# Final RMSNorm of an encoder layer with experts: which tiles are normed where in the last two experts

### What does this kernel compute?

```python
def rmsnorm(x, g):
    y = x * lax.rsqrt(jnp.mean(x * x, axis=-1, keepdims=True) + RMS_EPS)
    return y * g

def expert_choice_ffn(x, w_router, w_gate, w_up, w_down):
    ...
    gate, idx = lax.top_k(aff.T, cap)          # 128 and 64 tokens for each of 16 experts
    xe = xf[idx]
    hid = silu(xe @ w_gate[e]) * (xe @ w_up[e])
    ye = (hid @ w_down[e]) * gate
    out = zeros.at[idx].add(ye)
...
x = x + expert_choice_ffn(rmsnorm(x, norm2_g), ...)
return rmsnorm(x, final_g)
```

### What was edited?

Tiles 0 to 3 are squared and normed in expert 14, with one root there; their stores go out in the first steps of expert 15. Tiles 4 to 11 are read behind the scatter of 14, and squared and normed in steps 7 to 9 of expert 15 and behind its first down half. The rows of 14 are normed in step 8 of expert 15 and written before the stores of tiles 4 to 11. Loads and stores of the tiles are issued from the sync queue, which also issues the weight loads, instead of GpSimd. Tiles 7 to 10 reuse the buffers of tiles 0 to 3. The cut diff:

```diff
         def final_tile(t):
 
-            if t < 7:
-                return fin[:, t, :]
-            return moe_raw[(t - 7) // 2][:, D * ((t - 7) % 2):D * ((t - 7) % 2 + 1)]
+            if t < 11:
+                return fin[:, t % 7, :]
+            return moe_raw[0][:, 0:D]
+
+        norm_order = ((0, 1, 2, 3), (12, 13, 4), (5, 6, 7, 8), (14, 15, 9, 10, 11), (16, 17))
+
+        def squared(n):
+
+            order = [i for group in norm_order for i in group]
+            return order.index(n) + 1
...
+            def load_final(t):
+
+                if t == 7:
+                    sp.wait_ge(y_out, 16 * 4)
+                if t >= 4:
+                    sp.wait_ge(fss, squared(t - 4))
+                sp.dma_start(final_tile(t), acc_dram[t * P:(t + 1) * P, :]).then_inc(y_in[t % 4], 16)
+
+            def store_final(t):
+
+                sp.wait_ge(fy, t + 1)
+                sp.dma_start(y[t * P:(t + 1) * P, :], final_tile(t)).then_inc(y_out, 16)
+
+            with sp.Fori(0, LATE) as e:
                 for j in range(ECH):
                     load_moe(e, j)
+            for j in range(ECH):
+                load_moe(LATE, j)
+                if j == 5:
+
+                    sp.wait_ge(scattered, LATE + 1)
+                for t in {5: (0, 1), 6: (2,), 7: (3,)}.get(j, ()):
+                    load_final(t)
+            last = NE - 1
             for j in range(ECH - 4):
-                sp.wait_ge(w_lo_done, (NE - 1) * ECH + MOE_CHUNK + j + 1)
-                sp.dma_start(moe_raw[j % 4], w_moe[(NE - 1) * ECH + moe_src[j + 4]]).then_inc(moe_raw_in[j % 4][0], 16)
+                chunk_split(sp, last, j)
+                sp.dma_start(moe_raw[j % 4], w_moe[last * ECH + moe_src[j + 4]]).then_inc(moe_raw_in[j % 4][0], 16)
+                if j < 4:
+                    store_final(j)
+                if j == 5:
+
+                    sp.wait_ge(scattered, last + 1)
+                if j >= 5:
+                    load_final(j - 1)
+            for j in (8, 9, 10):
+                chunk_split(sp, last, j)
+                for t in ((7, 8), (9,), (10, 11))[j - 8]:
+                    load_final(t)
+
+            sp.wait_ge(fix_out, 32)
+            for t in range(4, NT):
+                store_final(t)
...
-            def load_final(t):
-                if t >= 6:
-                    pool.wait_ge(fss, t - 5 + (2 if t >= 13 else 0))
-                pool.dma_start(final_tile(t), acc_dram[t * P:(t + 1) * P, :]).then_inc(y_in[t % 6], 16)
-
-            def store_final(t):
-                pool.wait_ge(fy, t + 1)
-                if t >= 6:
-                    pool.wait_ge(y_out[t % 6], 16)
-                pool.dma_start(y[t * P:(t + 1) * P, :], final_tile(t)).then_inc(y_out[t % 6], 16)
-
-            def expert(e, loads=()):
+            def expert(e):
                 pool.wait_ge(xturn, (e + 1) * 4)
                 gather(e + 1)
-                for t, j in enumerate(loads):
-
-                    chunk_split(pool, e, j)
-                    load_final(t)
                 pool.wait_ge(cur_ready, e + 1)
                 pool.wait_ge(ys_done, e * 2 + 3)
                 pool.wait_ge(yp_done, e * 2 + 2)
                 pool.wait_ge(adds_done, e * 2 + 2)
-                for i in range(6 if loads else 0):
-                    pool.wait_ge(y_in[i], 32 if i == 0 else 16)
+                if e is LATE:
+
+                    for i in range(4):
+                        pool.wait_ge(y_in[i], 16)
...
-            for t in range(4):
-                store_final(t)
-            chunk_split(pool, last, 8)
-            load_final(7)
-            load_final(8)
-            store_final(4)
-            chunk_split(pool, last, 9)
-            load_final(9)
-            load_final(10)
-            store_final(5)
-            chunk_split(pool, last, 10)
-            load_final(11)
-            for t in range(6, NT):
-                store_final(t)
-            for i in range(6):
-                pool.wait_ge(y_out[i], 32)
-            pool.wait_ge(fixed, 2)
+            pool.wait_ge(y_out, 16 * 4)
+            pool.wait_ge(fixed, 1)
             pool.indirect_dma_start(out=y, in_=fix_s[:, :], in_offset=None, out_offset=rows_at(fi_s)
                                     ).then_inc(fix_out, 16)
+            pool.wait_ge(fixed, 2)
             pool.indirect_dma_start(out=y, in_=fix_p[:, :], in_offset=None, out_offset=rows_at(fi_p)
                                     ).then_inc(fix_out, 16)
-            pool.wait_ge(fix_out, 32)
+            pool.wait_ge(y_out, 16 * NT)
...
-            squares_at = {(NE - 2, 7): (0,), (NE - 2, 8): (1,), (NE - 2, 9): (2,), (NE - 2, 11): (3,),
-                          (NE - 1, 0): (4, 5), (NE - 1, 1): (6,), (NE - 1, 6): (12,), (NE - 1, 7): (13,),
-                          (NE - 1, 8): (7, 8), (NE - 1, 9): (9, 10)}
...
+            def final_stage(e, j):
+
+                for n in {(LATE, 6): (0,), (LATE, 7): (1,), (LATE, 8): (2, 3), (LATE + 1, 6): (12, 13),
+                          (LATE + 1, 7): (4,)}.get((e, j), ()):
+                    final_square(n)
+                if (e, j) == (LATE, 9):
+                    roots(1, small[:, 1, 0:4], small[:, 2, 0:4])
+                if (e, j) == (LATE + 1, 8):
+                    act.wait_ge(fms, 2)
+                    act.activation(small[:, 6, 0:1], small[:, 5, 0:1], ACT.Sqrt)
+                    act.activation(small[0:64, 6, 1:2], small[0:64, 5, 1:2], ACT.Sqrt)
+                    roots(2, small[:, 1, 4:5], small[:, 2, 4:5])
+                    final_square(5)
+                    final_square(6)
+                if (e, j) == (LATE + 1, 9):
+                    final_square(7)
+                    final_square(8)
+                    roots(3, small[:, 1, 5:9], small[:, 2, 5:9])
...
+                            for n in norm_order[3]:
+                                final_square(n)
+                            roots(4, small[:, 1, 9:NT], small[:, 2, 9:NT])
                         else:
-                            end_roots(1)
+                            final_square(16)
+                            roots(5, small[0:64, 5, 5:6], small[0:64, 6, 5:6])
+                            final_square(17)
...
+            def final_stage(e, j):
+
+                if (e, j) == (LATE, 8):
+                    dve.wait_ge(fss, squared(3))
+                    mean_squares(0, 4)
+                if (e, j) == (LATE, 9):
+                    roots_in(1, 0, 4)
+                if e == LATE and j >= 9:
+                    for t in ((0,), (1, 2), (3,))[j - 9]:
+                        final_norm(t)
+                if (e, j) == (LATE + 1, 7):
+                    dve.wait_ge(fss, squared(4))
+                    ts(small[:, 5, 0:1], small[:, 4, 0:1], 1.0 / D, EPS, ALU.mult, ALU.add)
+                    ts(small[0:64, 5, 1:2], small[0:64, 4, 1:2], 1.0 / D, EPS, ALU.mult, ALU.add)
+                    mean_squares(4, 5)
+                if (e, j) == (LATE + 1, 8):
+                    dve.wait_ge(frms, 2)
+                    own.step(dve.reciprocal(small[:, 7, 0:1], small[:, 6, 0:1]))
+                    own.step(dve.reciprocal(small[0:64, 7, 1:2], small[0:64, 6, 1:2]))
+                    roots_in(2, 4, 5)
+                    for rows, a, col in ((P, fix_s, 0), (64, fix_p, 1)):
+                        stt(out=a[:, :], in0=a[:, :], scalar=small[0:rows, 7, col:col + 1],
+                            in1=gain[0:rows, :], op0=ALU.mult, op1=ALU.mult).then_inc(fixed, 1)
+                    final_norm(4)
+                if (e, j) == (LATE + 1, 9):
+                    dve.wait_ge(fss, squared(8))
+                    mean_squares(5, 9)
+                    roots_in(3, 5, 9)
+                    final_norm(5)
+                    final_norm(6)
...
-                    if last and j == 2:
-                        dve.wait_ge(fss, 7)
-                        ts(small[:, 1, 0:7], small[:, 0, 0:7], 1.0 / D, EPS, ALU.mult, ALU.add).then_inc(fms, 1)
-                    if last and j == 3:
-                        dve.tensor_copy(fi_s[:, :], idx_s[:, NE - 2:NE - 1])
-                        own.link(dve.tensor_copy(fi_p[:, :], idx_p[:, NE - 2:NE - 1]))
-                        dve.wait_ge(frms, 1)
-                        own.link(dve.reciprocal(small[:, 3, 0:7], small[:, 2, 0:7]))
-                    if last and 3 <= j < 9:
-                        for t in (j - 3,) if j < 8 else (5, 6):
-                            final_norm(t)
+                    if unrolled:
+                        final_stage(e, j)
                     if j in (9, 11) and last:
                         half = (j - 9) // 2
                         for i in (0, 1) if half == 0 else (1, 0):
                             end_half(e, half, i)
                         if half == 0:
-                            dve.wait_ge(fss, 16)
+                            final_norm(7)
+                            final_norm(8)
+                            dve.wait_ge(fss, squared(11))
```

(140 more changed lines are left out.)

### Where does the old version spend its time?

How to read it: one execution, slowest core, us unless ns; L and a number is a source line. 1 busy time by engine, 2 the same in 40 slices (tenths; PEclk the granted TensorE clock), 3 DMA queues, 4 the chain that set the end, 5 groups by cost and what they waited for, 6 DMA issues and landing times. The chain is left out here.

```text
span 2151.0 us, 32511 instructions
## 1 busy us (share of the span) xinstructions
PE 1948.6 (91%) x12036; PEld 1738.0 (81%) x12036; DVE 1447.0 (67%) x2115; ACT 1084.8 (50%) x1603; POOL 571.6 (27%) x435
## 2 busy tenths in 40 slices
PE   6998897998888989988887599999999999999993
PEld 5887676787778978765776599999999999999993
DVE  2124944997762348979644677777777877787775
ACT  4233325887572143237632355555555565565573
POOL 2434335330853014354520111101100111111232
PEclk9999998999997999988888699999999999999997
DMA  5223222000003142220024477777777777777885
GB/s 189 92 90 122 79 78 79 1 1 1 17 25 127 60 186 98 75 102 1 16 94 157 137 240 242 244 248 249 253 259 246 244 261 259 245 248 262 284 291 192
DMA packets 55881, 327.78 MB, mean 152 GB/s; under 512 B 6576, under 2 KB 6704, under 8 KB 25200
## 3 DMA queue, kind: packets, MB, share of 16 engines
q1 hardware_dynamic: 34704, 251.33, 32.4%
q0 software_dynamic: 21088, 75.25, 11.4%
HBM read 291.16 MB, written 35.39 MB: 152 GB/s over the span
## 5 line engine op out<-in xcount | busy, mean ns | idle before, releaser
L1944 PE MATMUL psum<-xT,whi 128*128 128x384 f32 x1024 | 295.0, 360 | 1.4 <-DVE xT L1470 1.4
L1944 PE MATMUL psum<-xT,whi_x 128*128 128x384 f32 x1024 | 293.8, 359 | 0.0
L1612 PE MATMUL psum<-ht_hi,whi 128*128 128x512 f32 (+1 forms) x648 | 257.9, 398 | 19.7 <-DVE ht_lo L1079 11.4
L1496 DVE TENSOR_TENSOR wlo_x<-wraw_x,whi_x 128x2048 fp32r<-128x2048 f32 x96 | 218.3, 2286 | 57.6 <-ACT whi_x L993 57.6
L1945 PE MATMUL psum<-xT,wlo 128*128 128x192 f32 x1024 | 257.0, 251 | 0.0
L1945 PE MATMUL psum<-xT,wlo_x 128*128 128x192 f32 x1024 | 256.4, 250 | 0.0
L429 POOL TENSOR_TENSOR wlo<-wraw,whi 128x2048 fp32r<-128x2048 f32 x39 | 183.6, 4708 | 249.5 <-ACT whi L671 249.5
L1614 PE MATMUL psum<-ht_hi,wlo 128*128 128x512 f32 (+1 forms) x648 | 246.1, 380 | 0.0
L1613 PE MATMUL psum<-ht_lo,whi 128*128 128x512 f32 (+1 forms) x648 | 246.1, 380 | 0.0
L1496 DVE TENSOR_TENSOR wlo<-wraw,whi 128x2048 fp32r<-128x2048 f32 x94 | 213.3, 2283 | 20.9 <-ACT whi L993 20.9
L1945 PEld LDWEIGHTS psum<-xT,wlo 128*128 128x128 f32 x1024 | 196.5, 192 | 0.6
(11 more groups left out here) (344 smaller groups left out, 4528.7 us busy)
## 6 DMA issues: line engine op xcount, KB each, us to landing
wraw<-moe_chunks SPq DMA_DIRECT2D x96, 1024.0 KB, 4.9
wraw_x<-moe_chunks SPq DMA_DIRECT2D x96, 1024.0 KB, 6.0
wraw<-w_in_chunks SPq DMA_DIRECT2D x39, 1024.0 KB, 4.9
wraw<-w_out_chunks SPq DMA_DIRECT2D x8, 1024.0 KB, 6.5
xin<-x POOLq DMA_DIRECT2D x12, 512.0 KB, 5.1
x<-x POOLq DMA_DIRECT2D x6, 1024.0 KB, 7.1
acc_scratch<-x POOLq DMA_DIRECT2D x12, 512.0 KB, 2.9
h_scratch<-h POOLq DMA_DIRECT2D x12, 512.0 KB, 3.7
```

The lines of the kernel that those rows point to most:

```text
L1496: tt(moe_lo[i % 4], moe_raw[i % 4].rearrange("p (k n) -> p k n", k=KT), moe_hi[i % 4].bitcast(F32), ALU.subtract).then_inc(w_lo_done, 1)
L1612: mm(out, wh, xh, start=first, stop=False, **kw)
L1944: mm(bank[:, 0:2 * TOK], hi[:, k, cols], xT[:, k, :], start=(k == 0), stop=False)
```

### How fast was the old version?

| what | value |
|---|---|
| median of 3 runs | 2152.39 us (2152.35 to 2153.03) |
| the profiled execution: its own time | 2152.78 us |
| its span in the profile | 2151.0 us |
| TensorE busy (matmul) | 1948.6 us, 91% |
| VectorE busy | 1447.0 us, 67% |
| ScalarE busy | 1084.8 us, 50% |
| GpSimd busy | 571.6 us, 27% |
| mean granted TensorE clock | 0.949 |

### Faster or slower?

The kernel needs nearly the same time, 0.23% less.

The changed kernel takes 2146.61 us (median of 12 runs, 2144.50 to 2148.27) beside 2151.90 us (12 runs, 2150.27 to 2153.05) of the kernel before. The ratio is 0.9977, with a 95% interval of 0.997 to 0.9985: 5.3 us by the medians, 3.2 to 6.5 us by the interval. The profiled execution of the changed kernel took 2148.27 us, its span is 2146.5 us; it is 1.7 us slower than the median.

What follows compares the result with a forecast made beforehand. TensorE paces gate/up, but VectorE's late norms and GpSimd's queued writes end last. The last write 7.3 us earlier, less 0.3 us for delays in expert 14, gave 2145.4 us, between 2141.5 and 2149.8.

Steps and rivals of the forecast that it cites:

- TensorE waits 5.76 us for VectorE ahead of the last down part, and that goes: Expert 15: TensorE, done with gate/up near 2097.7 us, starts down at 2103.50 after waiting for VectorE's reductions; clock 0.69 and 0.74.
- It is the norms between the chunk splits that make VectorE late: Gate/up part of expert 15: seven norm tiles of about 1.27 us each, between chunk splits, put VectorE behind.
- The wait shrinks to about 0.7 us: Ahead of expert 15's down part: with the norms out of gate/up, TensorE's 5.76 us wait shrinks to about 0.7.
- Chunk 11's split ends near 2110.5 us and TensorE waits 2 to 3 us for it, off the path: Expert 15: split ends near 2110.5 instead of 2115.0 us, behind two fix norms and tile 4; TensorE's wait is harmless.
- VectorE has about 20 us left behind that split, to 2130.5 us: Behind chunk 11's split: norms 5 to 11, both halves and some 2 us waiting for ScalarE's squares, to 2130.5 us.
- the delay in expert 14: Expert 14, which takes in four norms in its down part: 0.3 us taken back from the gain for delays.
- The last two writes no longer queue behind stores and row writes; the last goes out at 2130.7 us: GpSimd at the end: last write issued near 2130.7 us instead of 2137.96, 7.3 us earlier.
- The other side: norms and a table load stall expert 14, late loads hold the tail, 2158.8 us: Four norms, a 1.28 us table load and late loads of tiles 9 to 11 add up to 6.4 us; slower: 0.06.

### Why was the prediction right in its direction and range, and where its terms missed?

I forecast 2145.4 us, 7.0 us less than before, in a range of 2141.5 to 2149.8; measured were 2146.61 us, 5.3 us less (0.9977, interval 0.997 to 0.9985). The main cause is that the end became shorter in two places of about the same size. VectorE no longer falls behind ahead of the last down part, and its last norm starts 2.6 us earlier, counted from a copy in expert 14. The rows of expert 14 are written before the tile stores instead of behind them, and the last write is issued 2.36 us behind the start of that norm instead of 4.23 us, which is another 1.9 us. Together the last write came 4.5 us earlier in the two profiles.

Both were put back. With the old order of the writes alone the last write came 2.7 us later and the kernel took 2150.41 us. With four norm instructions and the root's round trip put back into the gate/up part of expert 15 it came 4.1 us later, and the kernel also took 2150.41 us. (The intervals, 0.9984 to 1.0002 and 0.9986 to 1.0003 of the kernel before, just touch and just miss that of the changed kernel.) The second run carries more than VectorE's old burden, as four tiles are normed in expert 14 as well: its last norm was 1.5 us later than in the kernel before. So the two costs don't show that one gain needs the other. Counted from the copy, the last write was at 100.18 us before and at 98.35 us with VectorE relieved and the old order of the writes; an estimate for the new order with VectorE as late as before is 98.3 us (95.95 and 2.36). That is 1.8 and 1.9 us for the parts and 4.5 us for both; two profiles with the same code up to the last down part differed by 0.8 us in the start of the last norm, so nothing beyond their sum is shown.

The medians came nearer to the forecast than the profiles did, which is partly luck: the last write was forecast 7.3 us earlier and came 3.9 us earlier (4.5 from the copy), and the median of the changed kernel lies 1.7 us under its profiled execution.

**TensorE waits 5.76 us for VectorE ahead of the last down part, and that goes.** Right: it became 1.91 us, and the clock granted between 2098 and 2110 us rose from 0.69 and 0.74 to 1.00. The clock did not set the end: TensorE was done at 2124.5 us before and at 2124.1 us after, and VectorE took up its last results only at 2129.05 and 2127.04 us.

**It is the norms between the chunk splits that make VectorE late.** This step failed. Of the seven norms of expert 15 four stood ahead of this wait. Four norm instructions put back into steps 3 to 6 (4.8 us of VectorE) took the wait from 1.9 to 2.6 us only and left the time at 2146.61 us. The kernel before also took a root in step 2, with two table loads of 1.28 us and a wait of 2.22 us on ScalarE, for which VectorE stood 3.59 us. This round trip put back alone left the wait at 1.8 us and the time at 2145.76 us. Both together gave a wait of 5.9 us and 2150.41 us. VectorE's gaps in that part (in the changed kernel it stands for ScalarE or TensorE about 3.6 us from step 4 to step 7) hold the round trip or most of the norms; what is above them becomes TensorE's wait. I had looked at VectorE's timeline only from 2093.7 us on, where it was busy without a gap, and took the last thing on it for the cause.

**The wait shrinks to about 0.7 us.** It shrank to 1.9 us in the changed kernel's profile, and to 1.0 us in that of the run with the old write order, which has the same code up to there. ScalarE waited 1.70 us for the gathered rows of expert 14 and took their two squares ahead of the high part of chunk 9, and VectorE stood 1.63 us for that. With the squares moved behind chunk 9 the wait was 0.70 us, the last write 1.2 us earlier and the time 2145.6 us; by the time alone this is not told apart from the changed kernel, and beside the 1.0 us above the squares' share in the wait is not settled.

**Chunk 11's split ends near 2110.5 us and TensorE waits 2 to 3 us for it, off the path.** The wait was 2.82 us. The split ended at 2113.1 us, later by what the start of the down part was later.

**VectorE has about 20 us left behind that split, to 2130.5 us.** The 20 us were right (2113.1 to 2133.0 us, the end of the last norm), their start was 2.5 us late: about 1.3 us from gate/up of expert 15 ending later (2099.1 instead of 2097.7 us; 0.6 us of it was already there before expert 14's down part, so the delay in expert 14 is 0.7 us where I allowed 0.3), and 1.2 us from the wait.

**The last two writes no longer queue behind stores and row writes; the last goes out at 2130.7 us.** The mechanism is right: with the old order put back the last write came 2.7 us later in the profile, and the time was 3.8 us longer. Its size was too large by 0.9 us: I let the write follow the end of the last norm by 0.2 us instead of 3.0, and it follows by 1.08. The moment was 2134.07 us: 2.5 us from the late start, and 0.9 us because the write ahead of it took GpSimd 1.82 us to issue.

**The other side: norms and a table load stall expert 14, late loads hold the tail, 2158.8 us.** It did not come. TensorE waited 0.62 us for a chunk split in expert 14's down part, where it had not waited before, and no tile load stood on the chain that ended last. In the kernel before that chain ran through the load of tile 11, which GpSimd issued behind a tile store, but ScalarE waited only 0.32 us for it. The late loads and stores were not put back on GpSimd's queue, so what their move is worth is not shown. The move of the tiles to the sync queue, which the prediction did not weigh, belongs to the result as well: with the early tiles back on GpSimd's queue the kernel took 2153.9 us, because the gather of expert 14's rows then landed after 20.0 us instead of 11.4 and ScalarE stood 10.35 us for it. That run also issued the four early stores together just ahead of the gathers, so queue and order changed at once. How much of this would be left with the squares of those rows placed behind chunk 9 was not tried.

### What carries over to other kernels?

When one engine is late, follow its timeline back to its last idle time before naming what made it late: a stall four steps earlier and the work behind it share the same gaps, and putting each back alone shows little (0.7 us more of waiting, and none) where both together cost 3.8 us. Where two chains end within a few us of each other, here the last norm and the queued writes, price a change against the later one, and put back each part by itself: either of the two parts here, with the other undone, left a median 1.5 us under the kernel before, not to be told from nothing, and both were worth 5.3. Before reading a difference of one us from a single profile, look at two runs whose code is the same up to there: here they lay 0.9 us apart. An instruction that waits for a DMA is a risk in an engine's stream ahead of work that TensorE needs: here it cost up to 10.35 us when the gather landed late.

### What did the runs show of the hardware?

Where the early tile transfers stood, in queue and order, decided which transfer was late. With four tile stores and the tile loads on the sync queue, among eight weight chunks, the chunks took 10.6 and 13.0 us to land and the gather on GpSimd's queue 11.4 us; with the stores and three of the loads on GpSimd's queue it was 7.9, 10.8 and 20.0 us. From 2055 to 2104 us the DMA engines moved 322 and 302 GB/s. The gather was issued at the same distance from the copy, 43.6 and 43.5 us, but the stores stood closer ahead of it. The Trainium skill says on its page "DMA: Bandwidth & Descriptors", section "Queues, rings and completion order", that each DMA engine goes round-robin between the queues that have work, a packet at a time. The landing times of these two runs agree with it: a transfer shares its queue's turn with what stands in that queue.

A table load of ScalarE took 1.28 us and the next instruction started 0.02 us behind it (2104.67 to 2105.97 us in the changed kernel, directly behind the high part of a chunk):

```profile
2102.75 1.90 ACT L1019 ACTIVATE whi_x<-wraw_x 128x2048 fp32r<-128x2048 f32 x1
2104.67 1.28 ACT L1001 ACT_TABLE_LOAD   x1
2105.97 0.20 ACT L1001 ACTIVATE small<-small 128x1 f32<-128x1 f32 x1
```

The Trainium skill, on its page "ScalarE: Activation LUTs", section "What ACT_TABLE_LOAD costs", gives 1283 ns for the load and a further 1380 ns of draining for every switch. The trace agrees with the first; of the second these rows show nothing, and here the measurement decides.

In the changed kernel a wait of 2.82 us of TensorE lies in a window of 6 us with a granted clock of 0.86; from 2114 to 2118 us, behind the wait, the clock was 0.59 and 0.55, near the lower of its two levels (1.2 GHz of 2.4). The wait of 1.91 us left it at 1.00, and so did one of 2.64 us in the kernel with four norms back. The last down part ended at 2124.1 us with both waits, beside 2124.5 us in the kernel before, and neither set the end.
